# A fused diffusion layer on eight cores: another order for its opening, filter stage, weight loads and prompt states

## The chip, the cores and the metric

The kernel runs on one Trainium2 chip, as one program on all eight cores, with one execution per measurement. The cores do not talk to each other. The time is the device time of the slowest core in microseconds (us). Each core has TensorE (PE) for matrix products, ScalarE (ACT), VectorE (DVE), GpSimd (POOL) and SyncE (SP), which here only issues transfers. POOL issues transfers too. Engines wait for each other through semaphores; each engine runs its own list in order.

## The reference

One layer of a hybrid retention and Hyena network. Names in the kernel's text follow it.

```python
h = rmsnorm(x, norm1) * (1 + scale1) + shift1        # "sq", "rms", "hx", "h"; shift and scale come from c @ w_ada ("ada")
q, k, v, g, hu, g_ret, g_hy = split(h @ w_in)
o, s_f, s_b = bidir_retention(q, k, v, ...)          # chunks of 128, final states are outputs
y_ret = (silu(g) * head_groupnorm(o)) @ w_ret_o
u = short_conv3(hu, conv_w, conv_b)                  # "cv"
hv, hx1, hx2 = split(u)
kers = hyena_filters(...)                            # an MLP, a window, then division by the sum of |k|
z = hx1 * long_conv(hv, kers[0], bias[0])            # by FFT in the reference
z = hx2 * long_conv(z, kers[1], bias[1])
mix = sigmoid(g_ret) * y_ret + sigmoid(g_hy) * (z @ w_hy_o)
x = x + gate1 * (mix @ w_out)
h2 = rmsnorm(x, norm2) * (1 + scale2) + shift2
a, b = split(h2 @ w_ffn_in); x = x + gate2 * ((silu(a) * b) @ w_ffn_out)
y = rmsnorm(x, final_g)
```

D_MODEL is 1024, there are 4 heads of 128 by 128, 512 Hyena channels and a feed-forward width of 2816. There are 32 prompts of 256 tokens and 4 latent sequences of 1024.

## The kernel before

Each core works on 1536 tokens: two sets of 512, called a and b (one latent sequence, or four prompts), and a set c of 512 with two more prompts. Activations stand with features on the 128 partitions and 512 tokens along the row. SBUF is one arena laid out by hand. The eight PSUM banks are handed out in rings (`Banks.take`), and a step that takes a bank waits until the step that had it before is emptied.

The order of all work is one list, `ORDER`, written by `stage_order`. Each engine's program walks through it and emits its own part of every entry, so the place of an entry sets its place in the queues of PE, ACT, DVE and POOL at once. `spread(dense, side, upto)` strews a side list evenly over a dense one, up to its item `upto`. SP's queue is written by hand in `sync_program`, and so are the transfers at POOL's head and tail.

The stages, with their lines:

- Opening, to some 90 us: the MLP of the filters (`z`, L446 and L449), the filter samples (`eo`, PE L460, DVE L1192, window on ACT L901), the squares of x (`sq`, ACT L942, summed by POOL L1587 and L1590 for a and c, and for b by eight float32 matmuls `ss`, L519), the root (`rms`, ACT L948 and L951), `decay` (ACT L889 to L893, DVE L1178 to L1185), x times the root (`hx`, DVE L1280), h (ACT L967) and the first projections to Hyena (`hu`, PE L537). `ada` (L487) multiplies a piece of w_ada with the two conditioning vectors; there are twenty pieces.
- Filter stage, to 220 us, in chunks `ch`: |filter| maxima (`mx`, DVE L1203 and L1207, ACT L928), their sums over time (`norm`, PE L468) and channel columns (`sums`, ACT L908, PE L475), spectra (`kd`, PE L507), `hu`, short convolutions (`cv`, PE L560 to L562, ACT L1000), their turns (`trp`, `trm`, L569) and the forward transform (`fwd`, L606) with its complex product (`prod`, DVE L1303 to L1311).
- Then the inverse of the first long convolution (`inv1`, L621) and the transform of the second, mixed with set c's `hu`, `cv` and `trc`, the `ada` pieces 4 to 15 and the decay tables; then `inv2` (L634, DVE L1340 and L1343, POOL L1625) and k and v of set b, mixed with the prompts' own small convolution `ctx` (`cfwd` L647, `cprod`, `cinv1` L657, `cinv2` L670).
- Projections (L677, L684) mixed with the retention's state chain; then for each set the output list (`att` L758, `o` L772 to L778, `rstd` ACT L1097, `on` ACT L1108, `got` L786) and the merge (`gate` L797, `y` L813, sums DVE L1484 and L1491, `wo` L824). The prompts' final states are `cturn` (L709), `cdec` (DVE L1375) and `ckv` (L729, DVE L1399). From 640 us the feed-forward (L843, L854).

## Time and profile before

| | us |
|---|---|
| median of 3 runs (lowest, highest) | 1004.31 (1003.01, 1005.42) |
| the profiled execution | 1001.27 |
| its span on the slowest core | 999.7 |
| spans of cores 0 to 7 | 999.7, 990.3, 992.0, 999.5, 990.9, 998.4, 999.5, 990.8 |

| engine | busy us | share of the span |
|---|---|---|
| PE | 903.3 | 90% |
| DVE | 464.5 | 46% |
| ACT | 379.8 | 38% |
| POOL | 139.0 | 14% |

Of the chain that ended last 78% is PE, 8% DVE, 5% transfers, 3% ACT. PE's granted clock, in tenths of full speed over 40 equal slices of 25 us, reads 9967899999988999999989999999999999999997. The profile is one execution, read on the slowest core (core 0) if not said otherwise. Busy times leave out waits. PE's full clock is 2.4 GHz, its other level 1.2 GHz, and the granted clock of a stretch is the mean of the two as a share of the full one.

### The profile page before, as it was taken

How to read it: one execution, taken by the hardware profiler on the slowest of the kernel's cores; microseconds unless marked ns; L12 is line 12 of the kernel's file. 1: busy time of each engine (PE TensorE's matmuls, PEld its weight loads, DVE VectorE, ACT ScalarE, POOL GpSimd, SP SyncE). 2: the span in 40 equal slices, each digit the busy share in tenths (PEclk: the TensorE clock that was granted, in tenths of full speed). 3: DMA queues.
4: the chain of work that ended last, by engine and by line, in shares of the span. 5: the costliest groups of instructions: out<-in, count | busy, mean ns of one | idle time of the engine just before them, and what ended most of it. 6: DMA issues, size and time to landing. Idle time of an engine off the chain costs nothing.

```text
span 999.7 us, 14479 instructions; the slowest of 8 cores (990.3 to 999.7 us)
## 1 busy us (share of the span) xinstructions
PE 903.3 (90%) x4736; PEld 419.8 (42%) x4736; DVE 464.5 (46%) x890; ACT 379.8 (38%) x636; POOL 139.0 (14%) x241
## 2 busy tenths in 40 slices
PE   4766999999978799979987999999999999999994
PEld 1222344444533345535433444444444444444441
DVE  5855845555325816746557565531123222322224
ACT  3446444452752336456245453431113111231111
POOL 4403443212426110100000110200000000000000
PEclk9967899999988999999989999999999999999997
DMA  9991131037869692392313099999220002100122
GB/s 194 207 201 34 44 104 44 22 117 85 98 72 136 97 128 41 86 163 48 128 59 111 12 204 202 192 161 162 46 55 1 32 32 74 33 11 32 41 76 95
DMA packets 76914, 91.98 MB, mean 92 GB/s; under 512 B 3016, under 2 KB 54920, under 8 KB 76586
## 3 DMA queue, kind: packets, MB, share of 16 engines
q0 software_dynamic: 50032, 45.88, 33.0%
q1 hardware_dynamic: 26810, 45.18, 14.1%
q8 instruction: 41, 0.67, 0.3%
q14 instruction: 31, 0.25, 0.1%
HBM read 121.19 MB, written 15.73 MB: 137 GB/s over the span
## 4 chain that ended last, share of the span: by engine, by line
PE 78%; DVE 8%; DMA 5%; issue 4%; ACT 3%; POOL 1%; DVEq 0%; ACTq 0%; POOLq 0%; SPq 0%
PE ps L843 23%; PE ps L854 11%; PE ps L797 7%; PE ps L537 6%; PE ps L684 4%; PE ps L824 4%; PE ps L507 3%; PE ps L813 3%; PE ps L606 3%; DMA arena<-w_ho 2%; PE ps L677 2%; PE ps L621 2%; PE ps L634 1%; DMA arena<-w_ada 1%; PE ps L519 1%
## 5 line engine op out<-in xcount | busy, mean ns | idle before, releaser
L843 PE MATMUL ps<-arena 128*128 128x512 bf16 x1056 | 228.9, 379 | 0.0
L843 PEld LDWEIGHTS ps<-arena 128*128 128x128 bf16 x1056 | 103.3, 98 | 125.7 <-issue 1.7
L1535 DVE TENSOR_TENSOR arena<-ps,arena 128x512 bf16<-128x512 f32 x66 | 45.6, 692 | 164.7 <-PE ps L843 162.1
L854 PE MATMUL ps<-arena 128*128 128x512 bf16 x528 | 114.5, 379 | 0.0
L1140 ACT ACTIVATE arena<-ps 128x512 f32<-128x512 f32 x66 | 39.3, 595 | 144.2 <-PE ps L843 144.1
L797 PE MATMUL ps<-arena 128*128 128x512 bf16 x384 | 91.2, 393 | 1.4 <-ACT arena L1120 1.4
L1511 DVE SCALAR_TENSOR_TENSOR arena<-ps,sm,arena 128x512 f32<-128x512 f32 x48 | 36.0, 750 | 98.4 <-PE ps L854 78.5
L854 PEld LDWEIGHTS ps<-arena 128*128 128x128 bf16 x528 | 51.7, 98 | 62.2
L537 PE MATMUL ps<-arena 128*128 128x512 bf16 x288 | 72.6, 401 | 4.4 <-ACT arena L967 2.7
L1129 ACT ACTIVATE arena<-arena 128x512 f32<-128x512 f32 x48 | 30.2, 630 | 118.3 <-DVE arena L1511 99.1
L684 PE MATMUL ps<-arena 128*128 128x512 bf16 x288 | 66.9, 379 | 1.6 <-DVE arena L1343 1.6
L797 PEld LDWEIGHTS ps<-arena 128*128 128x128 bf16 x384 | 38.1, 101 | 48.1 <-issue 8.1
L1484 DVE SCALAR_TENSOR_TENSOR arena<-arena,ps 128x512 f32<-128x512 f32 x48 | 32.1, 684 | 40.7 <-PE ps L813 32.2
L872 ACT ACT_TABLE_LOAD x32 | 41.1, 1283 | 23.0 <-DVE arena L1511 20.8
L813 PE MATMUL ps<-arena 128*128 128x512 bf16 x192 | 45.3, 379 | 2.3 <-DMA arena<-w_ho 2.3
L537 PEld LDWEIGHTS ps<-arena 128*128 128x128 bf16 x288 | 28.4, 101 | 42.2 <-issue 15.7
L1120 ACT ACTIVATE arena<-ps 128x512 f32<-128x512 f32 x48 | 28.0, 594 | 44.6 <-PE ps L797 40.6
L824 PE MATMUL ps<-arena 128*128 128x512 bf16 x192 | 42.2, 379 | 0.8 <-DVE arena L1491 0.8
L684 PEld LDWEIGHTS ps<-arena 128*128 128x128 bf16 x288 | 27.1, 98 | 30.0 <-issue 2.0
L1691 POOL DMA_DIRECT2D arena<-w_f x12 | 10.5, 903 | 192.7 <-DVE arena L1511 144.1
L1000 ACT ACTIVATE arena<-ps,sm 128x512 bf16<-128x512 f32 x36 | 25.8, 746 | 26.4 <-PE ps L562 18.8
L1067 ACT CAST arena<-ps 128x512 bf16<-128x512 f32 x36 | 20.9, 585 | 37.9 <-PE ps L684 25.9
(224 smaller groups left out, 1231.4 us busy)
## 6 DMA issues: line engine op xcount, KB each, us to landing
arena<-w_in POOLq DMA_DIRECT2D x11, 1024.0 KB, 18.4
arena<-w_f POOLq DMA_DIRECT2D x10, 1024.0 KB, 30.3
arena<-w_ada POOLq DMA_DIRECT2D x16, 512.0 KB, 9.5
arena<-xT SPq DMA_DIRECT2D x3, 2048.0 KB, 19.0
arena<-xT SPq DMA_DIRECT2D x24, 256.0 KB, 5.6
x1s<-arena SPq DMA_DIRECT2D x24, 256.0 KB, 7.4
arena<-x1s SPq DMA_DIRECT2D x24, 256.0 KB, 2.7
yT<-arena SPq DMA_DIRECT2D x24, 256.0 KB, 2.1
```

Source lines behind the costliest of these rows:

```text
L537: ins = pe.matmul(ps, lhsT=WHU[:, k, ch * 128:(ch + 1) * 128], rhs=HT[t][:, k, :], start=k == 0, stop=k == 7)
L684: ins = pe.matmul(ps, lhsT=w[:, k, h * 128:(h + 1) * 128], rhs=HT[t][:, k, :], start=k == 0, stop=k == 7)
L797: ins = pe.matmul(ps, lhsT=w[oc // 4][:, k, oc % 4 * 128:(oc % 4 + 1) * 128], rhs=HT[t][:, k, :], start=k == 0, stop=k == 7)
L813: ins = pe.matmul(ps, lhsT=w[:, k, oc * 128:(oc + 1) * 128], rhs=src[:, k, :], start=k == 0, stop=k == 3)
L824: ins = pe.matmul(ps, lhsT=WO[:, k, oc * 128:(oc + 1) * 128], rhs=MIXT[:, k, :], start=k == 0, stop=k == 7)
L843: ins = pe.matmul(ps, lhsT=w[cb][:, k, c:c + 128], rhs=HT[t][:, k, :], start=k == 0, stop=k == 7)
L854: ins = pe.matmul(ps, lhsT=WF2[k][:, oc * 128:(oc + 1) * 128], rhs=UT[:, k, :], start=k == 0, stop=k == 21)
L872: act.preload_act_table_set(name)
L1140: act.activation(out=SA[ch % 2], in_=B["fa", t, ch], func=AF.Silu).then_inc(A.sem, 1); A("fa", t, ch)
L1484: v.scalar_tensor_tensor(out=tg, in0=tg, scalar=1.0, in1=B["y", t, oc, i], op0=ALU.add, op1=ALU.mult).then_inc(V.sem, 1); V("m", t, oc, i)
L1511: v.scalar_tensor_tensor(out=out, in0=B[stage, t, oc], scalar=g, in1=old, op0=ALU.mult, op1=ALU.add).then_inc(V.sem, 1); V(what, t, oc)
L1535: v.tensor_tensor(out=UT[:, ch, :], in0=B["fb", t, ch], in1=SA[ch % 2], op=ALU.mult).then_inc(V.sem, 1); V("ut", t, ch)
```

## The change

In the opening, the squares of set b move from behind set a's h to the filter groups 3 and 4 and are summed by POOL and one matmul; `ss` is gone. `decay`, `rms a` and the first `ada` follow them, `hx a` moves one group on, `h a` comes after group 9 beside `hx b`. In the filter stage the maxima, norms and sums are spread over one chunk more, the spectra `kd` s go from chunks 3 to 10 to chunks 6 to 10 (`when`), the forward transforms start one chunk later, and the `ada` pieces 4 to 11 come in here. The pieces 12 to 19 take the place in the following stage that 4 to 15 had, and `mod2`, which reads the last of them, stands behind it. The first four items of `ctx` move ahead of `inv2`. All of the prompts' final states go into the first merge, whose side list now runs over 16 items.

The transfers: x b is issued right behind x a, x c behind `hu b 1`, the third weight of `hu` and w_ada 4 to 7 behind `ada 3`; w_ho goes ahead of the waits for the chain states' stores and of the second halves of the gate weights. Some buffers move with this: the maxima's and w_ada's places, w_ada's semaphores, and the ring of banks of the first chunks.

```diff
-        if i == 3:
-            o += [("decay",)]
-        if i == 4:
-            o += [("rms", "a"), ("ada", 0), ("ada", 1), ("mod1",)]
-        if i in (5, 6):
-            o += [("hx", "a", k) for k in range(4 * i - 20, 4 * i - 16)]
-        if i == 7:
-            o += [("ada", 2), ("ada", 3)] + [("h", "a", k) for k in range(8)]
-        if i in (8, 9):
-            for k in range(4 * i - 32, 4 * i - 28):
-                o += [("sq", "b", k), ("ss", "b", k)]
+        if i in (3, 4):
+            o += [("sq", "b", k) for k in range(4 * i - 12, 4 * i - 8)]
+        if i == 5:
+            o += [("decay",), ("rms", "a"), ("ada", 0), ("ada", 1), ("mod1",)]
+        if i in (6, 7):
+            o += [("hx", "a", k) for k in range(4 * i - 24, 4 * i - 20)]
         if i == 8:
-            o += [("hu", "a", 0)]
-    o += [("rms", "b"), ("hu", "a", 1)] + [("diag", ch) for ch in range(2)]
+            o += [("rms", "b")]
+        if i == 9:
+            o += [("ada", 2), ("ada", 3)]
     for k in range(8):
-        o += [("hx", "b", k), ("h", "b", k)]
-    o += [("hu", "b", 0), ("hu", "b", 1)]
+        o += [("h", "a", k), ("hx", "b", k)]
+    o += [("hu", "a", 0)] + [("load", "ada", i) for i in range(4, 8)] + [("load", "whu", 2)] + [("diag", ch) for ch in range(2)]
+    o += [("h", "b", k) for k in range(8)]
+    o += [("hu", "b", 0), ("hu", "a", 1), ("hu", "b", 1)]
...
-    side = {0: [("mx", f, o, n) for f, n in terms[:5] for o in range(2)],
-            1: [("norm", f, o, n) for f, n in terms[:2] for o in range(2)] + [("sums", "c", 0), ("sums", "c", 1)] + [("norm", f, o, n) for f, n in terms[2:4] for o in range(2)] + [("mx", f, o, n) for f, n in terms[5:] for o in range(2)],
-            2: [("norm", f, o, n) for f, n in terms[4:] for o in range(2)] + [("sums", "s", 0), ("sums", "s", 1)] + [("sq", "c", k) for k in range(4)],
...
+    side = {0: [("mx", f, o, n) for f, n in terms[:4] for o in range(2)],
+            1: [("mx", f, o, n) for f, n in terms[4:8] for o in range(2)] + [("ada", 4), ("load", "ada", 8), ("ada", 5), ("load", "ada", 9)],
+            2: [("norm", f, o, n) for f, n in terms[:2] for o in range(2)] + [("sums", "c", 0), ("sums", "c", 1)] + [("norm", f, o, n) for f, n in terms[2:6] for o in range(2)]
+            + [("mx", f, o, n) for f, n in terms[8:] for o in range(2)] + [("ada", 6), ("load", "ada", 10), ("ada", 7), ("load", "ada", 11)],
+            3: [("norm", f, o, n) for f, n in terms[6:] for o in range(2)] + [("sums", "s", 0), ("sums", "s", 1), ("ada", 8)],
+            4: [("ada", 9), ("kd", 0, "c", 0), ("kd", 1, "c", 0)] + [("sq", "c", k) for k in range(4)],
+            5: [("ada", 10), ("ada", 11)] + [("sq", "c", k) for k in range(4, 8)], 6: [("rms", "c")],
+            7: [("hx", "c", k) for k in range(8)], 8: [("h", "c", k) for k in range(4)], 9: [("h", "c", k) for k in range(4, 8)]}
+    when = {6: [(0, 0), (0, 1)], 7: [(0, 2), (0, 3)], 8: [(1, 0)], 9: [(1, 1), (1, 2)], 10: [(1, 3)]}
...
-        if ch == 3:
-            o += side.pop(3)
-        if 3 <= ch < 7:
-            o.append(("kd", 0, "s", ch - 3))
-        elif 7 <= ch < 11:
-            o.append(("kd", 1, "s", ch - 7))
+        o += [("kd", q, "s", b) for q, b in when.get(ch, [])]
...
-        if 9 <= ch < 13:
-            o += [("fwd", 0, 2 * ch - 18), ("fwd", 0, 2 * ch - 17), ("prod", 0, ch - 9)]
+        if 10 <= ch < 14:
+            o += [("fwd", 0, 2 * ch - 20), ("fwd", 0, 2 * ch - 19), ("prod", 0, ch - 10)]
...
+    late = [("load", "ada", i) for i in (12, 13, 14)]
+    for i in range(12, 20):
         late.append(("ada", i))
-        if i + 3 < 16:
+        if i + 3 < 20:
             late.append(("load", "ada", i + 3))
     tables = [("tables", h4, m) for h4 in range(4) for m in range(2)]
-    first = spread(spread(hc, conv), late + [("pause",)])
-    o += spread(first, tables)
-    o += [("load", "wk"), ("load", "wv"), ("load", "ada", 16), ("load", "ada", 17), ("load", "wq"), ("load", "wg")]
...
+    first = spread(hc[:36], conv) + spread(hc[36:], ctx[:4])
+    first = spread(first, late + [("pause",)])
+    o += spread(first, tables)
+    o += [("mod2",), ("load", "wk"), ("load", "wv"), ("load", "wq"), ("load", "wg")]
...
-    o += spread([("inv2", cc) for cc in range(4)] + proj("k", "b") + proj("v", "b"), ctx)
-    o += [("load", "wro")]
-    o += spread(proj("k", "a") + proj("v", "a"), [("pause",), ("ada", 16), ("load", "ada", 18), ("ada", 17), ("load", "ada", 19), ("load", "gates", 0)])
+    o += spread([("inv2", cc) for cc in range(4)] + proj("k", "b") + proj("v", "b"), ctx[4:])
+    o += [("load", "wro"), ("load", "gates", 0)] + proj("k", "a") + proj("v", "a")
...
-    dense[6:6] = [("ada", 18), ("ada", 19), ("mod2",)]
...
-    o += spread(merge("a"), output_order("b") + prompt_states_order()[:6], upto=14) + wout("a")
-    o += spread(spread(merge("b"), norm2("a"), upto=8), 3 * [("pause",)] + prompt_states_order()[6:] + output_order("c"), upto=25)
+    o += spread(merge("a"), output_order("b") + prompt_states_order(), upto=16) + wout("a")
+    o += spread(spread(merge("b"), norm2("a"), upto=8), 3 * [("pause",)] + output_order("c"), upto=25)
...
-        def ss(t, k):
-            if k == 0:
-                B.take("rms", t, ring=(5,))
-                pe.wait_ge(*B.free("rms", t))
-            pe.wait_ge(A.sem, A["sq", t, k])
...
         def rms(t):
-            if t == "b":
-                return
-            ps = B.take("rms", t, ring=(4,) if t == "a" else ALL)
+            ps = B.take("rms", t, ring={"a": (4,), "b": (5,), "c": ALL}[t])
...
-            if k >= n and t == "b":
-                act.wait_ge(P.sem, P["ss", t, k - n])
-            elif k >= n:
+            if k >= n:
                 act.wait_ge(G.sem, G["sq", t, max(1, k - n)])
...
+            if (o, f, b) == (0, "s", 0):
+                v.wait_ge(P.sem, P["ada", 11])
...
                 if i == 4:
+                    pool.wait_ge(P.sem, P["ada", 3])
+                elif i in (12, 13):
                     pool.wait_ge(V.sem, V["prod", 0, 3])
-                elif i == 6:
+                elif i == 14:
                     pool.wait_ge(P.sem, P["trm", 7])
-                elif i in (16, 17):
-                    pool.wait_ge(P.sem, P["fwd", 1, 7, 1])
-                elif i > 6:
-                    pool.wait_ge(P.sem, P["ada", i - 3 if i < 16 else i - 2])
+                elif i > 7:
+                    pool.wait_ge(P.sem, P["ada", i - 4 if i < 12 else i - 3])
                 load_ada(i)
+            elif what == "whu":
+                pool.dma_start(out=WHU[:, :, i * 512:(i + 1) * 512], in_=weights(win_d, 2048 + 512 * i, 512)).then_inc(L_whu[i].sem, 16); L_whu[i]("all")
...
-        for i in range(3):
+        for i in range(2):
...
+        pool.wait_ge(P.sem, P["v", "c", 3])
+        pool.dma_start(out=WHO, in_=who_d.rearrange("(k p) n -> p k n", p=128)).then_inc(L_who.sem, 16); L_who("all")
         for i in range(2):
             pool.wait_ge(L_nf[i].sem, L_nf[i][3])
-        pool.wait_ge(P.sem, P["ada", 19])
         half_gates(1)
-        pool.wait_ge(P.sem, P["v", "c", 3])
-        pool.dma_start(out=WHO, in_=who_d.rearrange("(k p) n -> p k n", p=128)).then_inc(L_who.sem, 16); L_who("all")
...
         xt("a")
-        sp.wait_ge(L_wa[0].sem, L_wa[0][0])
         xt("b")
+        sp.wait_ge(P.sem, P["hu", "b", 1])
+        xt("c")
         sp.wait_ge(P.sem, P["ada", 1])
         spectra(0, 0)
         spectra(0, 1)
-        sp.wait_ge(A.sem, A["h", "a", 7])
-        xt("c")
```

What stands in ACT's queue in the opening, before: L901 is the window, L889 to L893 the decays, L948 and L951 the root, L967 is h, L942 a square, L976 the copy of `hu`.

```order
L901 ACTIVATE arena<-arena,sm 128x512 x2
L889 ACTIVATE sm<-sm 128x8
L891 ACTIVATE sm<-sm,arena 128x8
L893 ACTIVATE sm<-sm 128x24
L901 ACTIVATE arena<-arena,sm 128x512
L948 ACTIVATE arena<-ps,sm 128x512
L951 ACTIVATE arena<-arena 128x512
L901 ACTIVATE arena<-arena,sm 128x512 x3
L967 ACTIVATE arena<-arena,sm 128x512 x8
L942 ACTIVATE arena<-arena 128x512 x4
```

In the changed kernel, where these lines are L887, L875 to L879, L932 and L935, L951, L926 and L960:

```order
L926 ACTIVATE arena<-arena 128x512 x4
L887 ACTIVATE arena<-arena,sm 128x512
L926 ACTIVATE arena<-arena 128x512 x4
L887 ACTIVATE arena<-arena,sm 128x512
L875 ACTIVATE sm<-sm 128x8
L877 ACTIVATE sm<-sm,arena 128x8
L879 ACTIVATE sm<-sm 128x24
L932 ACTIVATE arena<-ps,sm 128x512
L935 ACTIVATE arena<-arena 128x512
L887 ACTIVATE arena<-arena,sm 128x512 x2
L932 ACTIVATE arena<-ps,sm 128x512
L935 ACTIVATE arena<-arena 128x512
```

The eight squares of b stand ahead of the decays and of set a's root instead of behind set a's h, and both roots come with no h between them.

PE's queue where the second inverse transform begins, before: L634 is `inv2`, L647 `cfwd`, L684 k, L657 `cinv1`, L677 v.

```order
L634 MATMUL ps<-arena 128x512 x16
L647 MATMUL ps<-arena 128x512 x4
L634 MATMUL ps<-arena 128x512 x32
L647 MATMUL ps<-arena 128x512 x4
L634 MATMUL ps<-arena 128x512 x16
L684 MATMUL ps<-arena 128x512 x8
L657 MATMUL ps<-arena 128x512 x4
L684 MATMUL ps<-arena 128x512 x8
L657 MATMUL ps<-arena 128x512 x4
L684 MATMUL ps<-arena 128x512 x8
L647 MATMUL ps<-arena 128x512 x4
L684 MATMUL ps<-arena 128x512 x8
```

In the changed kernel, with `inv2` at L620, `cfwd` at L633, k at L670, `cinv1` at L643, v at L663:

```order
L620 MATMUL ps<-arena 128x512 x32
L643 MATMUL ps<-arena 128x512 x4
L620 MATMUL ps<-arena 128x512 x16
L643 MATMUL ps<-arena 128x512 x4
L620 MATMUL ps<-arena 128x512 x16
L670 MATMUL ps<-arena 128x512 x8
L633 MATMUL ps<-arena 128x512 x4
L670 MATMUL ps<-arena 128x512 x24
L633 MATMUL ps<-arena 128x512 x4
L663 MATMUL ps<-arena 128x512 x24
L656 MATMUL ps<-arena 128x256 x16
```

Two `cfwd` are gone from between the inverse transforms, and the first k comes right behind the last of them.

PE's queue at the border of merge a and merge b, before: L813 is `y`, L824 `wo`, L797 a gate, L831 the second norm, L729 `ckv`, L709 `cturn`.

```order
L813 MATMUL ps<-arena 128x512 x8
L824 MATMUL ps<-arena 128x512 x64
L797 MATMUL ps<-arena 128x512 x16
L831 MATMUL ps<-arena 128x512
L813 MATMUL ps<-arena 128x512 x8
L729 MATMUL ps<-arena 128x128 x4
L797 MATMUL ps<-arena 128x512 x16
L729 MATMUL ps<-arena 128x128 x8
L709 MATMUL ps<-arena 128x128 x4
L813 MATMUL ps<-arena 128x512 x8
L709 MATMUL ps<-arena 128x128 x4
```

In the changed kernel, with `y` at L799, `wo` at L810, gates at L783, the norm at L817, `ckv` at L715 and `att` at L744:

```order
L799 MATMUL ps<-arena 128x512 x8
L715 MATMUL ps<-arena 128x128 x4
L783 MATMUL ps<-arena 128x512 x16
L715 MATMUL ps<-arena 128x128 x4
L799 MATMUL ps<-arena 128x512 x8
L715 MATMUL ps<-arena 128x128 x8
L810 MATMUL ps<-arena 128x512 x64
L783 MATMUL ps<-arena 128x512 x16
L817 MATMUL ps<-arena 128x512
L799 MATMUL ps<-arena 128x512 x8
L744 MATMUL ps<-arena 128x128 x4
L783 MATMUL ps<-arena 128x512 x16
```

The state products stand ahead of `wo` now, and behind the norm comes set c's attention.

## Rows read from the trace of the kernel before

**Rows 1.** Spans of the cores, core 1.

```profile
core 1: 990.3 us, clock 0.974
```

**Rows 2.** Busy time in stretches of core 0: busy us of each engine, clock, DMA share, GB/s.

```profile
220.00:300.00 80.00, 69.21 (x536) 36.33 (x534) 32.07 (x62) 38.75 (x81) 25.15 (x57) 0.94 0.68 80
300.00:340.00 40.00, 30.10 (x123) 12.56 (x124) 26.36 (x39) 10.86 (x21) 17.50 (x17) 0.91 0.99 145
500.00:570.00 70.00, 59.27 (x320) 28.46 (x319) 43.92 (x106) 35.83 (x62) 0.00 (x0) 0.90 0.19 61
```

**Rows 3.** What PE waited for: us in total, times, longest us.

```profile
PE ps L786 <- ACT arena L1108: 7.4, 4, 3.1
...
PE ps L487 <- DMA arena<-w_ada: 4.8, 1, 4.8
PE ps L729 <- DVE arena L1375: 4.8, 2, 3.9
...
PE ps L634 <- DVE arena L1311: 3.9, 1, 3.9
...
PE ps L813 <- DMA arena<-w_ho: 2.3, 1, 2.3
```

**Rows 4.** Timeline of the opening by engine: start, us, work, idle before it.

```profile
32.62 8.32 POOL L1590 TENSOR_TENSOR arena<-arena 128x512 f32<-128x512 f32 x6
41.13 0.22 ACT L893 ACTIVATE sm<-sm 128x24 f32<-128x24 f32 x1 [3.38 <-DVE sm L1182]
48.04 2.49 DVE L1280 TENSOR_TENSOR arena<-arena 128x512 f32<-128x512 f32 x4
50.45 2.47 DVE L1192 TENSOR_TENSOR arena<-ps,arena 128x512 bf16<-128x512 f32 x4
58.45 5.73 ACT L967 ACTIVATE arena<-arena,sm 128x512 bf16<-128x512 f32 x8
83.02 6.82 PE L537 MATMUL ps<-arena 128*128 128x512 bf16 x13 [0.33 <-ACT arena L967]
```

**Rows 5.** Transfers: SP's issues; landings of x b, w_in x3, late w_ada, wk.

```profile
4.71 17.79 SPq L1723 DMA_DIRECT2D arena<-xT x2
DMA to landing us min/median/max: 19.0/19.0/19.0
DMA to landing us min/median/max: 53.1/59.2/69.6
DMA to landing us min/median/max: 9.8/9.8/9.8
DMA to landing us min/median/max: 11.1/11.1/11.1
```

**Rows 6.** Timeline of the filter stage's start, DVE and PE.

```profile
91.94 0.42 DVE L1203 TENSOR_SCALAR arena<-arena 128x1024 uint16<-128x1024 uint16 x1
93.14 0.42 DVE L1203 TENSOR_SCALAR arena<-arena 128x1024 uint16<-128x1024 uint16 x1
96.18 3.54 PE L475 MATMUL ps<-arena 1*128 1x1 f32 x16 [2.23 <-ACT arena L908]
```

**Rows 7.** Second inverse transform, DVE's timeline and a piece of the chain.

```profile
302.46 6.47 PE ps L634 x16
325.83 1.64 DVE L1304 TENSOR_TENSOR arena<-arena 128x1024 bf16<-128x1024 bf16 x1
327.58 0.69 DVE L1306 TENSOR_TENSOR arena<-arena 128x1024 bf16<-128x1024 bf16 x1
```

**Rows 8.** Chain that ended last, merge b: start, us, what.

```profile
504.17 3.47 PE ps L797 x16
...
514.68 6.10 PE ps L797 x16
...
569.03 13.83 PE ps L824 x64
```

26 lines of the change are left out of this document (10 added, 16 removed).

## The prediction

> **What bounds the kernel now.** I read the spans of the cores first, then the page's busy shares, the table of stretches, the list of what TensorE (PE) waited for, and the chain of waits. The slowest core spans 999.7 us inside a program of 1001.27 us, and core 1 needs only 990.3 [rows 1]. PE is busy 90% of the span and carries 78% of the chain, so only its idle or half-clock time can be won. The table of stretches [rows 2] shows where that lies: 300 to 340 us has 30.1 us busy of 40 at a mean granted clock of 0.91, 500 to 570 us has 59.3 of 70 at 0.90, and 220 to 300 has 69.2 of 80. The list of waits [rows 3] names the causes: a w_ada weight at L487, VectorE's (DVE's) complex product ahead of the second inverse transform (L634), DVE's key decays ahead of the prompts' state products (L729), the normalised heads of ScalarE (ACT, L1108), and w_ho (L813). The first 90 us are a chain through all engines. Behind 640 us the instructions do not change, and the weights for it are issued on the same events, so I move it as a block.
>
> **The opening.** Today the squares of set b run late, on ACT and eight float32 matmuls. Now they run early on ACT and GpSimd (POOL), but ahead of the decays and of set a's norm on ACT. The second xT issue ends at 22.5 us and its load lands 19.0 us after its issue, at about 41 [rows 5]. Behind set a's load on the same queue I leave it at 41. POOL adds squares 1.39 us apart (8.32 by 6) [rows 4]. The last square of b waits for POOL's third add, so ACT is free at about 47 and POOL at 52. The decay round trip cost ACT 3.4 us of waiting [rows 4]; with its own work, set a's norm comes out at about 53. DVE then does four filter groups and two groups of hx, six times 2.5 us [rows 4], and reaches h at 67 or 68 (it was 58.45). From there all is faster: ACT does 8 h of a in 5.7 us, one copy, 8 h of b in 5.7, so hu b 0 ends at 81 and the sixteen matmuls behind it at 85 to 88 (13 took 6.82 at the low clock). Today they end at 89.8 [rows 4]. Gain 2 to 5, taken as 2.3. Bounds: a loss of 6 if a further wait of that size hits the longer ACT chain, a gain of 5.
>
> **The filter stage.** One term of the maximum costs DVE 1.2 us (two starts in rows 6), and the norm's copy on ACT now stands behind eight terms instead of five. So the sums come some 12 us behind hu b 1, where today PE gets there after 6 and waits 2.2 us [rows 6]. But PE has four hu, w_ada products and a convolution in between. I count 2 gained; from 0 to 4. The filter products kd are moved by three to four chunks and doubled up. Each feeds DVE 2.7 us of work against 3.7 on PE; their tables (fts) are issued a whole chunk ahead. Nothing.
>
> **The first long convolution to the second.** Four changes meet here.
> (1) The last product of prod 0 now starts right behind its transforms, since the convolution cv 11 went ahead of them. The wait at L621 grows by that cv, 1.3 us. The four inv1 stand closer to fwd 1: one more us. Loss 2.3; from 0 to 4.
> (2) Eight of sixteen late w_ada products move into the filter stage, where their weights have 10 us and more. In the slower cores one landed 9.8 us after issue [rows 5], and PE waited 4.8 for it [rows 3], so it had 5.0 us of work between issue and use, and some 1.5 at half clock behind it. The new last one (ada 19) stands as close: two hu (1.73 each), two small products, two convolutions and as much again of transforms, some 8.3 us of PE work, as today, from the convolution ahead of the table step to the use. It flies alone where two were issued 1.2 us apart. I leave 2 us of wait: gain 4.3; from 0 to 6. Core 1 did not have this wait, so it gains nothing here.
> (3) Two prompt transforms and their complex products (cfwd, cprod) leave the inverse stage for the one before. From 300 to 340 the idle time is 9.9 us and the clock costs 0.09 of 40, 3.6 more: 13.5 [rows 2]. The last prod 1 is now issued two hu earlier, so the 3.9 at L634 goes [rows 3]. The matmuls there took 6.47 for 16 at the low clock [rows 7]. By counts of its instructions at 0.69 (complex products six each, inverse four or six) DVE keeps about 24 us of work, PE by its matmuls at 0.216 about 32. What is late next is wk: it landed 11.1 us behind its issue [rows 5], its issue stays 4 to 5 us behind the last convolution, and k b 0 is now wanted after 14.8 us of inverse matmuls, not after 20: 1.5 left. Gain 12; from 7 to 14.
> In this stage two of DVE's products took 1.64 us where the same form takes 0.69 [rows 7], while POOL multiplied in SBUF. The Trainium skill (SBUF — State Buffer, "Who interferes with whom") has an exclusive port pair: DVE with two SBUF inputs and GpSimd reading SBUF block each other for a whole instruction. By that rule the moved cprods escape POOL's z2 work and save 2 us of DVE time, but the DMA issues, tables and halo copies of the earlier stage could catch them there. The rows give the same size, and the sum above does not use it.
> (4) ada 16 to 19 leave the projections: the same matmuls, elsewhere. Nothing.
>
> **w_ho.** PE waited 2.3 us for it [rows 3]. POOL issued it behind two waits for the chain states and behind two gate loads of 1 MB each; now it goes first, 25 us before use. The second gate halves go behind it and are wanted four merge steps later. Gain 2.3; from 1 to 2.3.
>
> **The merges.** Merge b with its side work runs from 504.2 to 569.0, where its output matmuls begin [rows 8]. Idle time in the stretch is 10.7 us [rows 2], and 16 matmuls took 6.10 us against 3.47 [rows 8]; all slow matmuls together I put at 4.5. That is 15. Its side list falls from 45 items to 27, and DVE's work from 44 us to about 35 in 47. What stays is set a's second norm and the heads' round trip: 2.5. So 12.7 goes. Merge a takes the items over. The matmuls move, at no net cost. But output b now goes at 3 items a step instead of 2.1. Between the second o of b and got b 0 PE has one gate (16 matmuls, 3.47 [rows 8]), one y of half that and two small ones, 5.6 us;  the chain of statistics, root, two table loads and ACT's heads I estimate at 6.5 or more; got b 2 and 3 likewise. I count 3 us of new wait. DVE has about 22 us of work in each half of merge a, against 21 to 23 on PE. Net gain 9.7; from 3 to 13.
>
> **Sum.** 2.3 + 2 - 2.3 + 4.3 + 12 + 2.3 + 9.7 = 30.3. The profiled run goes from 1001.27 to 971.0. The median of the runs shown is 1004.31, 3.0 more; I carry that over: 974.0. Core 1 gives the check: 990.3 less the same terms without the 4.3 is 964 to 966, so slow and fast cores come together.
>
> **Rivals.**
> A, merge a takes it back. For it: DVE and PE are level there, and today's output a, at 3 items a step of 1.73 us, holds most of the 7.4 us at L786 [rows 3]. Against it: those steps are 2.6 us here. If the waits of merge b return whole, 9.7 is gone: 984.
> B, the opening does not shorten. For it: ACT now holds the decays, norm a and everything of set a behind b's squares. Against: its waits are gone at the other end. With the bounds of both (a loss of 6 for a gain of 2.3, and nothing in the filter stage) the time is 10 more: 984.
> C, slower than before. Set a's half now needs x b. If the second transfer of the sync queue were served like the third weight of POOL's queue, which landed 69.6 us after issue, at 78.6 [rows 5], every step of set a shifts by 37.5 us and takes all: 1011. It decides from a landing at 41 + 30 = 71 us on. Against it: x b landed 19.0 after its issue in the midst of the same weights.
> The Trainium skill (DMA: Bandwidth & Descriptors, "Queues, rings and completion order") says that each engine takes turns between the queue rows it has work for, packet by packet. By that rule x b would stand behind set a alone and not behind the weights, which is against C.
> D, more than I count: no new waits in merge a, ada 19 in time, the opening at its best: 965.
> That the change does nothing has no case: the moved instructions stand where the chain was waiting.
>
> **Chances.** Forecast 0.55 (its own range 967 to 981), A 0.17, B 0.14, D 0.11, C 0.03. The range takes in both A and B and most of D: 960 to 990. About 0.2% is what a measurement of this kernel can tell from no change, so faster takes everything but C and the far ends of A with B together: 0.95, within 0.02, slower 0.03.
>
> **What would show it.** Right: hu b 1 ends at 85 to 88 us; sums c come about 12 us later without more than 3 us of wait; no prod wait at the first inv2, which starts 8 to 14 us earlier than today; no wait for w_ho; the wait at L729's successor gone; merge b under 51 us and merge a at 50 to 55. Wrong: x b landing past 45; PE below 0.9 busy between 90 and 120; waits for heads in merge a over 5 us; wk waited for by more than 3 us.

## The result

The changed kernel takes 991.98 us (median of 4 runs, 991.09 to 992.49) against 1003.66 for the kernel before (4 runs, 1002.94 to 1005.42). The ratio is 0.9883, with a 95% interval of 0.9867 to 0.9898: a gain of 1.2%. The forecast was 974.0, with a range of 960 to 990. The direction was right, the size was not, and the time lies outside the range. In some executions of every kernel the cores of one die, sometimes of both, show a lower granted clock and the time is some per cent longer; the ratios and intervals below leave these out, while the medians of the experiments hold them, which moves none by more than 0.7 us.

The profiled execution took 991.83 us where that of before took 1001.27. Its page begins:

```profile
span 990.3 us, 14461 instructions; the slowest of 8 cores (982.7 to 990.3 us)
PE 894.8 (90%) x4722; PEld 414.7 (42%) x4722; DVE 458.2 (46%) x890; ACT 380.0 (38%) x636; POOL 148.9 (15%) x248
```

PE is as busy as before and the span is shorter, so some idle time went. The view of all cores gives their spans. Core 0, on which the prediction was worked out, went from 999.7 to 986.3, and core 1 from 990.3 [rows 1] to 982.7. The slowest are now cores 2 and 5:

```profile
core 0: 986.3 us, clock 0.969
core 1: 982.7 us, clock 0.970
core 2: 990.2 us, clock 0.969
core 5: 990.3 us, clock 0.977
```

The busy time of core 0 in stretches is the counterpart of [rows 2]. The columns are PE, PEld, DVE, ACT and POOL busy, then the clock, the DMA share and GB/s. The last line is the first stretch in the kernel before, which [rows 2] do not have:

```profile
90.00:125.00 35.00, 23.82 (x160) 12.47 (x160) 19.40 (x54) 14.68 (x19) 16.37 (x30) 0.78 1.00 180
220.00:300.00 80.00, 71.77 (x466) 36.19 (x463) 42.35 (x72) 42.23 (x82) 21.57 (x50) 0.98 0.37 47
300.00:340.00 40.00, 34.92 (x201) 16.83 (x200) 26.51 (x47) 18.92 (x38) 18.01 (x23) 1.00 0.79 112
500.00:570.00 70.00, 66.49 (x345) 31.44 (x344) 46.29 (x99) 36.97 (x63) 6.13 (x7) 0.98 0.34 87
90.00:125.00 35.00, 29.74 (x120) 13.67 (x121) 29.02 (x65) 17.85 (x26) 19.30 (x33) 0.80 0.10 33
```

The two stretches that the prediction wanted to repair are repaired. From 500 to 570 PE is busy for 66.5 us instead of 59.3, and from 300 to 340 for 34.9 instead of 30.1, both at nearly full clock. Damage stands at 90 to 125: only 23.8 us busy of 35. Before, that stretch had 29.7 us, at nearly the same clock (0.80, now 0.78). This is the list of what PE waited for on core 0, which answers [rows 3]:

```profile
PE ps L523 <- DVE sm L1218: 14.0, 2, 10.0
PE ps L772 <- ACT arena L1092: 10.3, 7, 3.1
...
PE ps L607 <- DVE arena L1297: 3.5, 1, 3.5
...
PE ps L534 <- POOL arena L1620: 2.4, 1, 2.4
PE ps L592 <- DVE sm L1218: 2.4, 2, 1.3
PE ps L783 <- ACT arena L1104: 2.3, 2, 1.9
```

The waits for w_ada, for w_ho, for the key decays (then L729) and for the product ahead of the second inverse transform (then L634) are gone from it. The one for the heads (then L786, now L772) grew from 7.4 to 10.3 us. The first row is new and the largest of all: 14.0 us in two waits.

**Where the time went, step by step.** I read from PE's timeline of core 0 when each step starts, in both traces. The lengths of steps repeat on the other cores to a few tenths, outside three places: the opening, the stage with the late weights, and merge c. The inverse stage runs from the first inv2 to the last v of set b with the prompts' items beside them. Ends of matmuls are modelled and good to some tenths. In the column of the prediction, matmuls that only move are counted in as well. An `ada` item has 16 small matmuls and takes 0.47 us. Eight went into the filter stage, four of them out of the following stage and four out of the projections. Two transforms (1.7 us) and nine small prompt items (2.0 us) moved too.

| step on core 0 | before | after | change | predicted | miss |
|---|---|---|---|---|---|
| start to the end of hu b 1 | 89.8 | 88.6 | -1.2 | -2.3 | 1.1 |
| to the first inv1 | 133.2 | 147.1 | +13.9 | +4.1 | 9.8 |
| to the first inv2 | 79.4 | 76.0 | -3.4 | -4.5 | 1.1 |
| inverse stage | 47.6 | 34.7 | -12.9 | -13.7 | 0.8 |
| to merge a | 90.4 | 87.7 | -2.7 | -1.9 | -0.8 |
| merge a | 49.0 | 56.1 | +7.1 | +2.7 | 4.4 |
| its output matmuls | 14.6 | 13.8 | -0.8 | 0 | -0.8 |
| merge b | 64.9 | 51.6 | -13.3 | -14.7 | 1.4 |
| merge c | 43.3 | 44.4 | +1.1 | 0 | 1.1 |
| sum | | | -12.2 | -30.3 | 18.1 |

More than half of the miss stands in one row, the way from hu b 1 to the first long convolution. The merges hold 5.0 us of it (4.4 - 0.8 + 1.4).

**The new wait.** This is PE's timeline of the changed kernel on core 0, from the end of the first four hu (start, length, work, idle before it and what ended it):

```profile
78.86 9.73 PE L523 MATMUL ps<-arena 128*128 128x512 bf16 x24 [1.53 <-ACT arena L951]
88.42 0.94 PE L482 MATMUL ps<-arena 128*128 128x2 bf16 x32
99.34 5.33 PE L523 MATMUL ps<-arena 128*128 128x512 bf16 x16 [9.98 <-DVE sm L1218]
...
107.53 1.91 PE L470 MATMUL ps<-arena 1*128 1x1 f32 x16 [0.60 <-ACT arena L894]
...
128.46 6.12 PE L523 MATMUL ps<-arena 128*128 128x512 bf16 x16 [3.99 <-DVE sm L1218]
```

And this is what DVE did meanwhile:

```profile
88.69 0.69 DVE L1276 CAST arena<-ps 128x512 bf16<-128x512 f32 x1 [3.45 <-PE ps L523]
89.30 0.41 DVE L1187 TENSOR_SCALAR arena<-arena 128x1024 uint16<-128x1024 uint16 x1
89.82 0.76 DVE L1191 TENSOR_TENSOR arena<-arena 128x512 bf16<-128x512 bf16 x2
...
98.36 0.76 DVE L1191 TENSOR_TENSOR arena<-arena 128x512 bf16<-128x512 bf16 x2
99.04 0.22 DVE L1218 TENSOR_TENSOR sm<-ps,sm 128x4 f32<-128x4 f32 x2
```

PE finished `ada` 4 and 5 (L482) at 89.4. The hu behind them, a 2 and b 2, needs nothing of their result. But hu a 2 is to write the PSUM bank in which `ada` 4 lies, since `take` deals banks out in turn. `ada` draws from banks 0 to 3, the early hu from banks 0 to 5, and both came to bank 2. The bank is free when DVE has read `ada` 4 into sm (L1218). In the one list of the order that read stands behind sixteen `mx` items (eight maximum terms, each with two), which take 9.7 us of DVE (89.30 to 99.04). So PE stood 9.98 us for a read of 0.2 us, and the sixteen matmuls behind it took 5.3 us instead of 3.6. At 128.46 it is the same once more: `ada` 8 and hu a 4 share a bank, and the read of `ada` 8 stands behind DVE's work on the second filter's sums. The Trainium skill (PSUM — Partial Sum Buffer, "Engine vs sequencer instructions") says that the queues of ScalarE, VectorE and GpSimd are strict FIFO; the row of 0.22 us behind 9.7 us of other work agrees.

### The profile page after: what moved, and what is told of

The parts are those of the page before. It is cut to its first block, busy times and chain, and to the rows that moved or that the text cites. A ratio compares the mean times of both kernels' runs of the same rounds, so it can differ in the third digit from the quotient of the medians.

```text
span 990.3 us, 14461 instructions; the slowest of 8 cores (982.7 to 990.3 us)
## 1 busy us (share of the span) xinstructions
PE 894.8 (90%) x4722; PEld 414.7 (42%) x4722; DVE 458.2 (46%) x890; ACT 380.0 (38%) x636; POOL 148.9 (15%) x248
## 4 chain that ended last, share of the span: by engine, by line
PE 81%; DVE 7%; ACT 4%; issue 3%; DMA 2%; POOL 2%; DVEq 0%; ACTq 0%; POOLq 0%; SPq 0%
PE ps L829 23%; PE ps L840 12%; PE ps L523 7%; PE ps L783 7%; PE ps L670 5%; PE ps L810 4%; PE ps L502 3%; PE ps L799 3%; PE ps L592 3%; PE ps L663 2%; PE ps L607 2%; PE ps L620 1%; ACT arena L1092 1%; DMA arena<-pw 1%; POOL arena L1576 1%
## 5 line engine op out<-in xcount | busy, mean ns | idle before, releaser
L829 PE MATMUL ps<-arena 128*128 128x512 bf16 x1056 | 228.9, 379 | 0.0
L840 PE MATMUL ps<-arena 128*128 128x512 bf16 x528 | 114.5, 379 | 0.0
L523 PE MATMUL ps<-arena 128*128 128x512 bf16 x288 | 78.9, 420 | 18.8 <-DVE sm L1218 14.3
L783 PE MATMUL ps<-arena 128*128 128x512 bf16 x384 | 91.4, 393 | 3.0 <-ACT arena L1104 3.0
L840 PEld LDWEIGHTS ps<-arena 128*128 128x128 bf16 x528 | 51.6, 98 | 62.3
L670 PE MATMUL ps<-arena 128*128 128x512 bf16 x288 | 65.8, 379 | 0.0
L783 PEld LDWEIGHTS ps<-arena 128*128 128x128 bf16 x384 | 38.1, 101 | 50.0 <-issue 10.0
L1470 DVE SCALAR_TENSOR_TENSOR arena<-arena,ps 128x512 f32<-128x512 f32 x48 | 32.2, 686 | 38.2 <-PE ps L799 30.1
L799 PE MATMUL ps<-arena 128*128 128x512 bf16 x192 | 45.4, 379 | 0.0
L810 PE MATMUL ps<-arena 128*128 128x512 bf16 x192 | 42.1, 379 | 0.2 <-DVE arena L1477 0.2
L670 PEld LDWEIGHTS ps<-arena 128*128 128x128 bf16 x288 | 27.4, 98 | 29.5
L455 PE MATMUL ps<-arena 128*128 128x512 bf16 x40 | 22.3, 592 | 16.3 <-DVE sm L1218 6.9
```

The lines of the kernel that those rows point to most:

```text
L523: ins = pe.matmul(ps, lhsT=WHU[:, k, ch * 128:(ch + 1) * 128], rhs=HT[t][:, k, :], start=k == 0, stop=k == 7)
L670: ins = pe.matmul(ps, lhsT=w[:, k, h * 128:(h + 1) * 128], rhs=HT[t][:, k, :], start=k == 0, stop=k == 7)
L783: ins = pe.matmul(ps, lhsT=w[oc // 4][:, k, oc % 4 * 128:(oc % 4 + 1) * 128], rhs=HT[t][:, k, :], start=k == 0, stop=k == 7)
L799: ins = pe.matmul(ps, lhsT=w[:, k, oc * 128:(oc + 1) * 128], rhs=src[:, k, :], start=k == 0, stop=k == 3)
L810: ins = pe.matmul(ps, lhsT=WO[:, k, oc * 128:(oc + 1) * 128], rhs=MIXT[:, k, :], start=k == 0, stop=k == 7)
L829: ins = pe.matmul(ps, lhsT=w[cb][:, k, c:c + 128], rhs=HT[t][:, k, :], start=k == 0, stop=k == 7)
```

## The experiments

Each kernel was timed in five rounds against the kernel before on the same chip. That kernel's median there was 1004.0, 1004.1, 1001.7 and 1002.8 us in the four sets (e1 to e4; e5 and e7 to e9; e10 to e12; e13), so the ratios are the safer comparison across sets.

| kernel | median us | ratio to before | 95% interval |
|---|---|---|---|
| changed kernel | 991.98 | 0.9883 | 0.9867 to 0.9898 |
| e1_banks | 991.09 | 0.9866 | 0.9848 to 0.9883 |
| e2_ada_first | 983.15 | 0.9799 | 0.9785 to 0.9812 |
| e3_merge_old | 999.46 | 0.9956 | 0.9940 to 0.9972 |
| e4_ctx_back | 1001.45 | 0.9981 | 0.9968 to 0.9994 |
| e5_merge_only | 1000.81 | 0.9964 | 0.9945 to 0.9983 |
| e7_who_old | 994.80 | 0.9912 | 0.9890 to 0.9934 |
| e8_opening_old | 990.70 | 0.9880 | 0.9846 to 0.9914 |
| e9_got_later | 987.68 | 0.9834 | 0.9807 to 0.9862 |
| e10_terms_split | 981.89 | 0.9805 | 0.9790 to 0.9820 |
| e11_halo_first | 982.21 | 0.9812 | 0.9795 to 0.9830 |
| e12_states_split | 980.25 | 0.9787 | 0.9770 to 0.9803 |
| e13_ctx_half | 984.36 | 0.9813 | 0.9793 to 0.9833 |

### The filter stage: the bank or the terms

**e1_banks**

```diff
-            ps = B.take("ada", i, ring=LOW)
+            ps = B.take("ada", i, ring=LOW if i not in (4, 5) else (i,))
+            if i in (4, 5):
+                B.turn[LOW] += 1
```

> The changed kernel with one thing altered: ada 4 and ada 5 write PSUM banks 4 and 5 instead of 2 and 3, which the next two hu take. Nothing moves in any engine's order. Theory (bank): TensorE stood 9.98 us at L523 behind hu b 1 only because hu a 2 takes the bank of ada 4, and VectorE reads ada 4 behind sixteen maximum terms (9.6 us). With other banks the two hu run in that time, and the first convolution waits for the same read instead: 7 us of the 10 come back, 985. Rival (terms): TensorE must wait for the sixteen terms in any case, since the norms and sums behind them need them, and the wait only changes its name: 990 to 992.

The median fell by 0.9 us, which the intervals don't tell from nothing. PE's timeline of core 0 shows what became of the wait:

```profile
99.64 0.58 PE L548 MATMUL ps<-arena 128*128 128x512 bf16 x1 [6.72 <-DVE sm L1220]
...
127.25 3.19 PE L525 MATMUL ps<-arena 128*128 128x512 bf16 x7 [4.65 <-DVE sm L1220]
```

The two hu now run at once, and at full clock, where I had counted 7 us for them. They cover 3.5 us, and then the first convolution takes bank 4 and waits 6.7 us for the same read. The way from hu b 1 to the first inv1 is 144.4 us on average over the cores, 3.4 less than in the changed kernel (147.8), just the work of the two hu. Most of this does not reach the program's time, since merge c took 47.2 us on average in this profiled execution against 44.7 (see merge c below). So the bank was the immediate cause, but changing it only moves the wait by as many matmuls as stand before the next use. The expectation of 7 us back was wrong.

**e2_ada_first**

```diff
-    side = {0: [("mx", f, o, n) for f, n in terms[:4] for o in range(2)],
-            1: [("mx", f, o, n) for f, n in terms[4:8] for o in range(2)] + [("ada", 4), ("load", "ada", 8), ("ada", 5), ("load", "ada", 9)],
+    side = {0: [("ada", 4), ("load", "ada", 8), ("ada", 5), ("load", "ada", 9)] + [("mx", f, o, n) for f, n in terms[:4] for o in range(2)],
+            1: [("mx", f, o, n) for f, n in terms[4:8] for o in range(2)],
...
-            3: [("norm", f, o, n) for f, n in terms[6:] for o in range(2)] + [("sums", "s", 0), ("sums", "s", 1), ("ada", 8)],
+            3: [("ada", 8)] + [("norm", f, o, n) for f, n in terms[6:] for o in range(2)] + [("sums", "s", 0), ("sums", "s", 1)],
```

> The changed kernel with ada 4 and ada 5 put ahead of the maximum terms in the one list of the order, and ada 8 ahead of the norms and sums of the second filter instead of behind them. Theory (bank): both waits at L523 for the reads of ada (9.98 and 3.99 us) go, VectorE reads within a microsecond; the terms are then later by 0.5 us, and 2 us of waits for the sums take their place: 12 less 2, so 981 to 983. Rival (terms): the norms wait for the terms instead, and no more than 2 us is won: 990.

It won 8.8 us: 983.15, at the upper end of the theory. PE's timeline of core 0:

```profile
85.37 0.94 PE L482 MATMUL ps<-arena 128*128 128x2 bf16 x32
86.76 3.40 PE L523 MATMUL ps<-arena 128*128 128x512 bf16 x15 [0.45 <-DVE sm L1218]
91.39 1.02 PE L463 MATMUL ps<-arena 128*1 128x512 bf16 x4
97.96 3.54 PE L470 MATMUL ps<-arena 1*128 1x1 f32 x16 [5.54 <-ACT arena L894]
```

The wait of 9.98 has become 0.45, and the second one is gone. What is late next are the sums, 5.5 us behind the norms, because ACT's copy stands behind its eight absolute values. The way to the first inv1 is 137 to 138 us on most cores, 137.4 on average. That is 4 us over the kernel before (133.4), and it is the length that the prediction had for this step (+4.1). In part that is luck: the prediction wanted no more than 3 us of wait for the sums and had "four hu" to cover their 12 us. They do come 12.6 us behind hu b 1 here (85.4 to 98.0), but the order has two hu (a 2 and b 2) and one pair of convolutions in between, and PE is through with these, the `ada` and the norms at 92.4, after 7 us. The wait of 5.5 that this leaves was offset by waits of the kernel before that are gone: 2.5 us at the norms (L468) and 1.2 at a later hu.

**e10_terms_split**

```diff
-            1: [("mx", f, o, n) for f, n in terms[4:8] for o in range(2)],
+            1: [("mx", f, o, n) for f, n in terms[4:6] for o in range(2)],
...
-            + [("mx", f, o, n) for f, n in terms[8:] for o in range(2)] + [("ada", 6), ("load", "ada", 10), ("ada", 7), ("load", "ada", 11)],
+            + [("ada", 6), ("load", "ada", 10), ("ada", 7), ("load", "ada", 11)] + [("mx", f, o, n) for f, n in terms[6:] for o in range(2)],
```

> e2_ada_first (983.15) with four maximum terms moved from ahead of the first sums to behind them, so that ScalarE and VectorE come to the norm's copy (srow) 2.4 us earlier; ada 6 and 7 ahead of those terms. Theory (the terms hold the sums): the wait of 5.54 us at the first L470 falls to 3, and nothing behind waits longer: 980 to 981. Rival (only moved): the second filter's sums are late by as much, or VectorE's read of the turned hu: 983.

The edit is shown against e2. The wait for the sums fell from 5.54 to 2.87 us, as expected, and on four cores (0, 2, 4, 7) the way to the first inv1 is 131 to 134 us, 5 shorter. On the other four it is 140 to 142. The timeline of core 1 has the reason:

```profile
115.18 0.56 PE L482 MATMUL ps<-arena 128*128 128x2 bf16 x16 [4.31 <-DMA arena<-w_ada]
```

PE comes to `ada` 8 earlier than its weight. That weight was issued at 90.1 and landed at 115.0, behind x c, which was issued just before it and landed at 107.7; the DMA share from 102 to 122 us is 1.08. On core 0 the weight took 19.5 us instead of 24.9, and PE did not wait. Why it lands later on four of the cores stays open. The slowest core sets the time, so the ratio is that of e2 (0.9805 and 0.9799).

### The stage before the inverse transforms, and the inverse stage

**e4_ctx_back**

```diff
-    first = spread(hc[:36], conv) + spread(hc[36:], ctx[:4])
-    first = spread(first, late + [("pause",)])
+    first = spread(spread(hc, conv), late + [("pause",)])
...
-    o += spread([("inv2", cc) for cc in range(4)] + proj("k", "b") + proj("v", "b"), ctx[4:])
+    o += spread([("inv2", cc) for cc in range(4)] + proj("k", "b") + proj("v", "b"), ctx)
```

> The changed kernel with the first four prompt items (two transforms, two complex products) back in the inverse stage, all twelve spread there, and the stage before it in the old mixing. Theory (spacing): VectorE is late in the inverse stage with them; the stage takes 47 us instead of 34.7 and the one before it gets 3 us shorter, so 1000 to 1001. Rival (prod 1 3): the gain of the inverse stage came from the last product of the first convolution being issued two hu earlier and from the clock, and the four items give 3 or less: 993 to 995.

1001.45: with this one part undone, most of the gain of the change is lost. PE's waits in both stages together, on core 3:

```profile
PE ps L642 <- DVE arena L1296: 3.6, 1, 3.6
...
PE ps L619 <- DVE arena L1296: 2.9, 1, 2.9
...
PE ps L669 <- DVE arena L1328: 1.6, 1, 1.6
```

The first two are DVE's complex products, late for the inverse transforms; the third is DVE's read of an inverse transform's bank, which the keys are to write. In the changed kernel the inverse stage has none of them: the stretch on its core 3 shows no idle time at full clock.

```profile
312.00:347.00 35.00, 35.00 (x180) 17.43 (x179) 24.07 (x41) 11.00 (x21) 15.65 (x16) 1.00 0.93 130
```

The means over the cores are 70.7 us to the first inv2 and 45.3 in the inverse stage, against 76.0 and 34.7. So the four items save 10.6 us in the one and cost 5.3 in the other, of which 1.7 is their own matmuls. The 3.6 that is left are small waits for ada reads and for ACT (one of 2.4 us is looked at under e11). That is 5.3 us net where the median lost 9.5. Most of the rest stands in steps that the edit does not touch: 1.1 us in the projections, 0.8 in merge a and 0.9 in merge c, in the means of the profiled executions.

**e13_ctx_half**, on top of e12 (below)

```diff
-    first = spread(hc[:36], conv) + spread(hc[36:], ctx[:4])
+    first = spread(hc[:36], conv) + spread(hc[36:], ctx[:2])
...
-    o += spread([("inv2", cc) for cc in range(4)] + proj("k", "b") + proj("v", "b"), ctx[4:])
+    o += spread([("inv2", cc) for cc in range(4)] + proj("k", "b") + proj("v", "b"), ctx[2:])
```

> e12_states_split (980.25) with two of the four early prompt items (the second transform and its complex product) back in the inverse stage. All four early cost 5.3 us in the stage from the first inv1 to the first inv2 (76.0 against 70.7) and saved 10.6 in the inverse stage (34.7 against 45.3). Theory (both sides in proportion): half of each, 2.6 saved and 5.3 lost, so 983. Rival (threshold): VectorE's backlog in the inverse stage only shows from the third and fourth item on, so the stage stays at 36 or less and the time falls to 978.

984.36 against 980.25; the intervals of the two ratios overlap, so this rests on the lengths of the steps. The stage before takes 72.3 us (3.6 saved) and the inverse stage 42.8 (8.1 lost). The loss is not in proportion: one early pair of a transform and a product gains 2.5 us of the 10.6, the second pair the other 8.1.

**e11_halo_first**

```diff
-    o += spread(first, tables)
+    first = spread(first, tables)
+    for c in (10, 11):
+        first.remove(("halo_c", c))
+        first.insert(first.index(("hu", "c", c)) + 1, ("halo_c", c))
+    o += first
```

> e2_ada_first (983.15) with POOL's edge copies of prompt chunks 10 and 11 (halo_c) directly behind their hu instead of behind a table step. Theory: TensorE's wait of 2.44 us at L534 for POOL goes, and what is late next there is the read of an ada bank at 0.5: 981. Rival: the wait is only handed to the first inv2, which already waits 1.14 us for ScalarE: 983.

No change against e2: the ratio is 0.9812. On core 3 the wait is still there, and the lines of DVE and POOL tell what it is for:

```profile
300.58 0.38 PE L538 MATMUL ps<-arena 128*128 128x512 bf16 x1 [2.44 <-POOL arena L1624]
...
299.50 0.76 DVE L1301 TENSOR_TENSOR arena<-arena 128x1024 bf16<-128x1024 bf16 x1
300.18 0.15 DVE L1222 TENSOR_TENSOR sm<-ps,sm 128x4 f32<-128x4 f32 x1
```

POOL's edges of chunk 11 are done at 297.2, so it is not they. L1624 is the last sum of a table step, which this convolution does not read; it only happens to end at 300.56. The convolution (chunk 10) takes bank 1, in which `ada` 19 lies, and DVE's read of `ada` 19 (here L1222) stands behind a whole complex product, from 295.84 on. It ends at 300.33, and PE starts 0.25 us later, as it does behind the `ada` read of chunk 9's convolution (295.82 to 296.08). So the wait of 2.4 us at L534 in the changed kernel is of the same kind as those of the filter stage: a bank that an `ada` piece holds while its read stands behind other work of DVE. No run moved that read, so this is read from the traces and the order, not shown by an experiment.

### The merges

**e3_merge_old**

```diff
-    o += spread(merge("a"), output_order("b") + prompt_states_order(), upto=16) + wout("a")
-    o += spread(spread(merge("b"), norm2("a"), upto=8), 3 * [("pause",)] + output_order("c"), upto=25)
+    o += spread(merge("a"), output_order("b") + prompt_states_order()[:6], upto=14) + wout("a")
+    o += spread(spread(merge("b"), norm2("a"), upto=8), 3 * [("pause",)] + prompt_states_order()[6:] + output_order("c"), upto=25)
```

> The changed kernel with the two lines of the merges as before: six items of the prompts' states in merge a, the rest in merge b, spread to step 14. Theory (taken back): in the traces merge b lost 13.3 us and merge a gained 7.0, of which w_ho hides 2.3, so the merge part is worth about 4: 996. Rival (as predicted): it is worth 9.7, and what is missing lies elsewhere: 1001 to 1002. Second rival: nothing, 992.

The median rose by 7.5 us, between the theory and the predicted size. By the lengths of the steps, merge a is 8 us shorter without this part (48.1 against 56.0), its output matmuls 0.4 longer, and merge b 13 longer (64.7 against 51.6). That is 5.6 us, and the rest of the 7.5 stands in no step that the edit touches.

**e5_merge_only**, the same two lines changed in the kernel before

> The kernel before with the two lines of the merges changed and nothing else. Theory (additive): undoing these lines in the changed kernel cost 7.5 us of the median, so doing them here gives the same: 1003.7 less 7, 996 to 998; merge b 52 us instead of 64.9, merge a 7 longer. Rival (needs the rest): merge a here also holds the wait for w_ho and the same heads, takes everything back, and the time stays at 1002 to 1004. The prediction's own size of this part, 9.7, would give 994.

1000.81, between the theory and the rival: a gain of 3.3 us, whose interval (0.9945 to 0.9983) leaves out no change, but smaller than in the changed kernel. Merge b takes 51.4 us here too. Merge a takes 55.8 to 59.1, since on some cores the wait for w_ho is still in it. So the two lines alone are worth 3 to 5 us, and 5.6 to 7.5 with the rest.

**e7_who_old**: w_ho issued behind the second gate halves again

```diff
+        for i in range(2):
+            pool.wait_ge(L_nf[i].sem, L_nf[i][3])
+        pool.wait_ge(P.sem, P["ada", 19])
+        half_gates(1)
         pool.wait_ge(P.sem, P["v", "c", 3])
         pool.dma_start(out=WHO, in_=who_d.rearrange("(k p) n -> p k n", p=128)).then_inc(L_who.sem, 16); L_who("all")
-        for i in range(2):
-            pool.wait_ge(L_nf[i].sem, L_nf[i][3])
-        half_gates(1)
```

> The changed kernel with POOL issuing w_ho behind the second gate halves, as before. Theory: the first output projection of merge a waits for it again, 2.3 us or somewhat more, and that shifts everything behind: 994 to 995. Rival: the heads of set b are late in merge a anyway (3.1 us at L772), and a wait of 2.3 us ahead of them gives them time, so nothing or under 1 us is lost: 992 to 993.

994.8, as the theory had it. The row on core 3:

```profile
443.42 1.89 PE L799 MATMUL ps<-arena 128*128 128x512 bf16 x8 [2.59 <-DMA arena<-w_ho]
```

Four cores pay it, four don't (merge a 58.4 to 59.0 against 55.8 to 56.1). The intervals of the ratios overlap a little, but the step shows the price.

**e9_got_later**, on top of e2: three empty items ahead of got b 0

```diff
-    o += spread(merge("a"), output_order("b") + prompt_states_order(), upto=16) + wout("a")
+    o += spread(merge("a"), output_order("b")[:11] + 3 * [("pause",)] + output_order("b")[11:] + prompt_states_order(), upto=16) + wout("a")
```

> e2_ada_first (983.15) with three empty items ahead of got b 0 in the side list of merge a, so that the turned heads of set b are wanted one merge step (some 5.6 us of TensorE work) later. Theory (pace): the 3.1 us that TensorE waits there for ScalarE's heads goes, and with it the low clock behind it at most: 979 to 981. Rival (load): VectorE and ScalarE are the bound of merge a with these items, so the wait comes back at the prompts' state products or at got b 2 and 3: 983.

Slower than e2 by 4.5 us (3.5 by the ratios), worse than the theory and the rival. In the list of waits from 422 to 500 us on core 0, the heads hold 3.6 us, which are the two waits ahead of the merge that every kernel here has. Those inside it are gone. But a new row stands above them:

```profile
PE ps L715 <- DVE arena L1361: 4.9, 2, 2.4
PE ps L772 <- ACT arena L1092: 3.6, 2, 2.6
PE ps L783 <- ACT arena L1104: 1.8, 2, 1.1
```

The prompt items are pushed together at the end of the merge, and DVE's key decays (L1361) come late for their products. This is the very wait that the change had removed from merge b. Merge a takes 59.8 us, where e2 has 55.9 to 58.3, and on four cores its output matmuls take 1.7 more.

**e12_states_split**, on top of e2: half of the prompts' states in each merge

```diff
-    o += spread(merge("a"), output_order("b") + prompt_states_order(), upto=16) + wout("a")
-    o += spread(spread(merge("b"), norm2("a"), upto=8), 3 * [("pause",)] + output_order("c"), upto=25)
+    o += spread(merge("a"), output_order("b") + prompt_states_order()[:12], upto=16) + wout("a")
+    o += spread(spread(merge("b"), norm2("a"), upto=8), 3 * [("pause",)] + prompt_states_order()[12:] + output_order("c"), upto=25)
```

> e2_ada_first (983.15) with the second half of the prompts' states (twelve items) in merge b, between before (eighteen items there) and the changed kernel (none). Theory (balance): merge a falls from 56 us to 51 or 52, merge b rises from 51.6 by the moved work and little waiting to 57: 983 to 985. Rival (the wait returns): merge b starts with VectorE's key decays, 3.9 us at L715 and a slow gate behind it, as in the kernel before: 988 or more. Rival (pace): fewer items a step relieve the heads in merge a, and the time is 980 or less.

980.25, the fastest of all; the ratio, 0.9787, overlaps that of e2 (0.9799). Merge a falls to 48.7 us and merge b rises to 56.6, together 2 us less. The stretches of core 3, merge a first, show it:

```profile
424.00:487.00 63.00, 62.87 (x364) 31.58 (x365) 42.01 (x99) 28.04 (x52) 0.00 (x0) 0.97 0.48 107
487.00:544.00 57.00, 49.84 (x285) 24.70 (x284) 37.54 (x90) 33.08 (x58) 0.00 (x0) 0.94 0.22 66
```

In merge a PE now has no wait to speak of. With 36 side items instead of 48 the heads of set b come in time. In e9 they did so too, with all 48 items and an empty step ahead of the first got, so it was the pace of the list that made them late. In merge b they wait instead: a got of set c for 2.45 and the product behind it for 4.0 us, because output c has less room there.

### The opening

**e8_opening_old**, on top of e2: the order of before for the first 90 us

```diff
-        if i in (3, 4):
-            o += [("sq", "b", k) for k in range(4 * i - 12, 4 * i - 8)]
...
+        if i in (8, 9):
+            for k in range(4 * i - 32, 4 * i - 28):
+                o += [("sq", "b", k), ("ss", "b", k)]
...
         xt("a")
+        sp.wait_ge(L_wa[0].sem, L_wa[0][0])
         xt("b")
```

> e2_ada_first (983.15) with the opening of before: the squares of set b late, on ScalarE and eight float32 matmuls, set a's h and first hu ahead of them, x b issued only behind the first w_ada. Theory (rival B of the prediction): the new opening is worth 1 us at the last hu b 1, and nothing further in, so 983 to 985. Rival (as predicted): it is worth 2.3 at hu b 1 and helps the filter terms, 986 or more.

990.7, 7.5 us slower than e2, on the side of the rival. At hu b 1 the new opening is worth 3.3 us, more than both had said. This is core 1 in the old opening:

```profile
66.67 6.52 PE L517 MATMUL ps<-arena 128*128 128x512 f32 x8 [5.08 <-ACT arena L940]
...
76.27 3.67 PE L517 MATMUL ps<-arena 128*128 128x512 f32 x8 [0.49 <-ACT arena L940]
```

There they are, the float32 matmuls that wait for ACT's late squares. In the means over the cores hu b 1 ends at 90.9 instead of 87.6 us, and the first inv1 starts 3.0 us later. By the end of the last matmul it has become 7.2. The other 4 are no step of the opening. On four cores the stage before the inverse transforms took 79 us instead of 75.9 and on most cores merge a 58.3 instead of 55.9, with slow matmuls behind waits that e2 has too. Why the clock fell behind them more often there, no run here shows.

## Why the prediction was wrong

**Opening.** Forecast: hu b 1 ends at 85 to 88, and x b lands at 41. It landed at 43.0, and the squares of b, which wait for it, start at 43.2:

```profile
43.16 2.19 ACT L926 ACTIVATE arena<-arena 128x512 f32<-128x512 f32 x4 [4.21 <-DMA arena<-xT]
```

hu b 1 ended at 88.6 on core 0, 0.6 past the range, and between 85.8 and 89.3 on five others (on cores 2 and 4 a record is missing there). In the mean over the cores it came 3.5 us earlier than before. So the mechanism held, and the 2.3 was undervalued: e8 gives 3.3 at this point. Rival B (the opening does not shorten) and rival C (x b lands like a late weight, past 71) are refuted.

**Filter stage. This is the step that failed.** The prediction said that between hu b 1 and the sums "PE has four hu, w_ada products and a convolution", and counted 2 us gained. PE could not start that work. The first of those hu takes the bank of the first w_ada product, and the read that frees it stood behind the sixteen `mx` items that the text itself had priced at 1.2 us a term, two items each. PE waited 14.0 us in two such waits, the sums came 18.9 us behind hu b 1 instead of 12, and the step missed by 9.8 us on core 0. The sum had no term for a wait on a bank. With the reads ahead of the terms (e2) the step had the length forecast.

A second slip is hidden behind the first: only two hu stand there, not four. In e2, where nothing blocks them, PE waited 5.5 us for the sums, against the mark of no more than 3, and the forecast length came out by offsets.

The sign that the prediction had set, PE below 0.9 busy between 90 and 120, was seen: 20.1 us of 30. But it could not have told right from wrong, since the kernel before has 24.7 of 30, below 0.9 as well. Another mark failed plainly: the first inv2 was to start 8 to 14 us earlier, and it starts at 311.7 instead of 302.5, 9.2 later.

The rule that it left out was that a moved product brings a read on another engine and a bank with it. I had followed where the matmuls went and not where L1218 stood on DVE. The lists of the order contain it: sixteen `mx` items, then L1218.

**First long convolution to the second.** Part (1), the wait at L607 for the last product, was forecast to grow by 1.3, and went from 2.2 to 3.5 us. Part (2), the wait for w_ada, is gone altogether, where 2 us had been left. But the stage is 76.0 us long on every core. It was about 72.4 (71.9 to 72.9) on the cores that had not had that wait, so these lost 3.6 where 0.2 gained was forecast. That is the cost of the early prompt items, which e4 shows as 5.3 us of stage for 1.7 us of matmuls; the prediction had charged the matmuls alone. Part (3), the inverse stage, was forecast at 12 of gain beyond the moved work and gave 11.2. The wait for wk that it expected (1.5) did not come. Part (4) was nothing, and the projections were 0.8 us better than that.

DVE's products that had taken 1.64 us [rows 7] are gone: of the 72 of this form none is over 0.95 us in the changed kernel. The three long ones of before cost 2.5 us over 0.69 each. The long ones had run beside POOL's product of the second inverse (L1625). By the Trainium skill's rule of the exclusive port pair (SBUF — State Buffer, "Who interferes with whom") the move was worth 2 us of DVE time, if nothing of POOL's caught the products in the earlier stage. The trace agrees as to the size; products that ran beside POOL's table steps (L1617, L1618) in the changed kernel took 0.94 us at most.

**w_ho.** The wait of 2.3 went, and e7 puts its price at 2.8 us of the median. Right.

**Merges. The term was mis-sized.** Forecast: merge b 12.7 less of waiting, merge a 3 us of new waiting, net 9.7. Measured on core 0, moved work apart: merge b 11.3 less and merge a, with w_ho's 2.3 taken into account, 7.4 more; its output matmuls gave 0.8. That is 4.7 net. The mechanism was the forecast one, "output b now goes at 3 items a step instead of 2.1", and its size was more than double. Inside merge a the heads of set b held PE for 3.1, 0.5 and 1.0 us, and the first gate ran at the low clock, 5.2 us instead of 3.6 (timeline of core 0):

```profile
434.15 5.18 PE L783 MATMUL ps<-arena 128*128 128x512 bf16 x16
442.71 0.22 PE L758 MATMUL ps<-arena 128*128 128x128 bf16 x1 [0.44 <-DVE arena L1438]
452.26 0.38 PE L772 MATMUL ps<-arena 128*128 128x128 bf16 x4 [3.09 <-ACT arena L1092]
```

In the kernel before the same gate took 3.61 us behind the same two waits (2.6 and 1.0), so this 1.6 us of low clock is not explained by the pace of the list. The bound given for the net gain was 3 to 13, so this lies within it, near rival A (merge a takes it back), which had an end of 0. e3 gives 5.6 us by steps and 7.5 by the median. The waits for heads in merge a add up to 4.6 us, just under the 5 that were to mean wrong. Merge b came to 51.6 and merge a to 56.1, so the marks "under 51" and "50 to 55" were both just missed.

**Merge c and the slowest core.** The prediction had nothing here, and said that slow and fast cores come together. They did not: the spread was 9.4 us and is 7.6. The cause of the old spread, w_ada, is gone. Cores 2 and 5 are the slowest by another cause, a merge c of 46.8 to 47.6 us where core 1 has 43.4. The chain of core 2 has it:

```profile
571.24 9.97 DMA x1s<-arena
...
581.32 1.43 DVE arena L1514 x2
...
582.90 1.28 ACT L858
584.20 0.61 ACT arena L1104
...
584.94 5.30 PE ps L783 x16
```

The store of the last piece of x1 landed 10 us after its issue there (7.4 on core 1), the second norm of set b waited for it, and a gate stood behind the norm on ACT. In the kernel before merge c took 42.5 to 44.5 us. In the experiments too it varies from core to core, 42.5 to 49.8 us. In the fourteen profiles of this case, with eight cores each, it follows that store: at most 44.5 us wherever the store landed within 8.5 us, and 47.1 or more wherever it took over 9.5. Why the store is late on some cores, no run here shows. In the changed kernel it makes the program's time 4 us later than core 0's, and between the experiments it shifts the medians by a few us, which is why their steps are compared as well.

**The carry.** I had added 3.0 us from the profiled execution to the median; of the changed kernel the two are 0.15 us apart. The account closes like this. The steps of core 0 miss 18.1 us up to the end of merge c, and behind that its span ends 1.2 us sooner than before. The slowest core is 4.0 us behind core 0, which makes 20.9 against the forecast 971.0 of the profiled run. The carry that was 2.85 too large hid part of it, by luck, and 18.0 is left.

## What to carry to other kernels

When a product is moved, follow all that it drags along: the weight, the matmuls, the bank or buffer that it takes out of turn, and above all the instruction that empties the bank, on its own engine's queue. Ask what stands ahead of that instruction there, and who takes the bank next; nine microseconds of a 990 us kernel hung on the places of three reads of 0.2 us (e2). Here another bank only put the wait off by the matmuls up to its next use (e1), and an earlier read removed it. Where the engine that the profile names for a wait does nothing that is needed, look at who holds the bank (e11).

A side list that is moved into another stage is paid for in pace. Too many items a step make round trips late (merge a), too few steps at the end make decays late (e9), and half and half was better than either end by the lengths of the two merges (105.3 us together, against 107.4 with all in merge a, e2, and 112.8 with most in merge b, e3), though the median of e12 is not clear of that of e2.

On eight cores a gain on one path can be hidden by four cores that wait for something else there (e10), so read the step on every core before it is booked.

## What the runs showed of the hardware

In the changed kernel the length of a step repeats across cores within some 0.4 us where no transfer is waited for: 34.6 to 34.8 us for the inverse stage, 55.8 to 56.1 for merge a, on all eight. But some steps of other runs have two lengths with the same waits: merge a 55.9 and 58.3 us in e2. Nearly the whole difference is slow matmuls.

A wait can cost more than itself, by the clock, but not every one does. Behind 9.98 us of waiting sixteen matmuls took 5.3 us instead of 3.6, and behind 3.48 us in merge c of core 2 5.30 again; behind 3.09 us in merge a of core 0 they took 3.62, and behind 1.90 us in merge c 3.61.
